# Second query unit and both key units of 384 tokens made between the last V rows, with 16 V rows on VectorE in the last two groups and another order of the decay chain

**Profile.** How to read it: one execution, slowest core, us unless ns; L and a number is a source line. 1 busy time by engine, 2 the same in 40 slices (tenths; PEclk the granted TensorE clock), 3 DMA queues, 4 the chain that set the end, 5 groups by cost and what they waited for, 6 DMA issues and landing times. The chain is left out here.

```text
span 3028.2 us, 26603 instructions
## 1 busy us (share of the span) xinstructions
PE 2637.7 (87%) x8945; PEld 1591.3 (53%) x8945; DVE 1517.2 (50%) x3312; ACT 612.9 (20%) x1291; POOL 1671.4 (55%) x1273
## 2 busy tenths in 40 slices
PE   8995998758768777777987898999999999999999
PEld 7653443323223222223434555678888854678887
DVE  6864656556565666555676545444415534221121
ACT  2221222112121122112221132321110123221100
POOL 5304666666666666666675648546665401156664
PEclk9997999979999999998998999999999999999999
DMA  6347999999999999999999955125436320122232
GB/s 204 112 134 291 369 385 347 368 355 367 370 369 385 359 387 362 368 373 371 356 402 338 384 164 183 66 98 179 148 99 216 115 69 28 44 91 95 95 105 85
DMA packets 329451, 729.49 MB, mean 241 GB/s; under 512 B 24981, under 2 KB 191811, under 8 KB 329347
## 3 DMA queue, kind: packets, MB, share of 16 engines
q0 software_dynamic: 150720, 549.52, 47.7%
q1 hardware_dynamic: 141186, 140.94, 14.5%
q10 hardware_dynamic: 37440, 37.75, 3.9%
HBM read 726.03 MB, written 2.10 MB: 240 GB/s over the span
## 5 line engine op out<-in xcount | busy, mean ns | idle before, releaser
L2711 DVE CUSTOM_DVE_ANT_0 arena<-arena,ps 128x1024 f32<-128x1024 f32 x508 | 613.9, 1216 | 261.8 <-DMA arena<-in_expert_u_dram,arena 170.3
L1022 PE MATMUL ps<-arena 128*128 128x512 f32 x1152 | 575.5, 630 | 176.6 <-DMA arena<-in_expert_v_dram,arena 80.8
L1631 POOL DMA_INDIRECT arena<-in_expert_u_dram,arena x508 | 482.7, 950 | 291.9 <-issue 148.1
L1022 PEld LDWEIGHTS ps<-arena 128*128 128x128 f32 x1152 | 215.7, 198 | 503.0 <-issue 318.7
L1022 PE MATMUL ps<-work,arena 128*128 128x512 f32 x776 | 385.9, 630 | 87.0 <-DMA work<-in_expert_v_dram,arena 46.8
L1631 POOL DMA_INDIRECT arena<-in_expert_v_dram,arena x308 | 290.8, 944 | 181.7 <-issue 89.3
L1599 POOL TENSOR_TENSOR wlo<-wring,whi_f 128x2048 fp32r<-128x2048 f32 (+1 forms) x60 | 302.9, 5048 | 22.6 <-DVE n_lo L2851 11.9
L1022 PEld LDWEIGHTS ps<-work,arena 128*128 128x128 f32 x776 | 145.0, 197 | 308.1 <-issue 188.6
L1593 POOL TENSOR_SCALAR whi_f<-wring 128x2048 fp32r<-128x2048 f32 (+1 forms) x60 | 125.4, 2090 | 285.8 <-DMA wring<-in_ffn_w_in_dram 169.3
L723 PE MATMUL ps<-n_hi,wlo 128*128 128x512 f32 x1024 | 255.1, 391 | 0.1
L1631 POOL DMA_INDIRECT work<-in_expert_v_dram,arena x204 | 195.7, 959 | 87.7 <-issue 51.2
(11 more groups left out here) (400 smaller groups left out, 3557.3 us busy)
## 6 DMA issues: line engine op xcount, KB each, us to landing
wring<-in_ffn_w_in_dram SPq DMA_DIRECT2D x44, 1024.0 KB
arena<-in_ada_w_dram ACTq DMA_DIRECT2D x24, 1024.0 KB, 5.5
wring<-in_ffn_w_out_dram SPq DMA_DIRECT2D x16, 1408.0 KB
wring<-in_gla_w_in_dram SPq DMA_DIRECT2D x16, 1024.0 KB
arena<-in_ada_w_dram POOLq DMA_DIRECT2D x12, 1024.0 KB, 5.9
work<-in_ada_w_dram ACTq DMA_DIRECT2D x12, 1024.0 KB, 5.3
wring<-in_w_in_dram SPq DMA_DIRECT2D x9, 1024.0 KB
wring<-in_w_q_dram SPq DMA_DIRECT2D x8, 1024.0 KB
```

Source lines behind the costliest of these rows:

```text
L1022: mm = e.matmul(ps[:, 6 + q, :], diag[:, k, :], slot_of(row_)[:, q * 512:(q + 1) * 512], start=first, stop=last)
L1631: e.indirect_dma_start(slot_of(row_), None, expert_u if kind == "u" else expert_v, bass.IndirectOffsetOnAxis(ap=idx_flat[:, n * TOPK + k:n ...
L2711: inc(e.tensor_tensor_reduce(slot_of(row_), slot_of(row_), ps[:, 4:6, :].rearrange("p a k -> p (a k)"), 1.0, 0.0, ALU.mult, ALU.add, dots[ ...
```

**Timings so far.**

| | before |
|---|---|
| time, median of 3 runs | 3039.62 us (3019.64 to 3051.65) |
| profiled execution | 3029.9 us, span 3028.2 us |
| TensorE busy (matmuls) | 2637.7 us, 87% |
| VectorE / ScalarE / GpSimd busy | 1517.2 / 612.9 / 1671.4 us |
| experts' V rows, TensorE (both groups of L1022) | 575.5 + 385.9 us busy |
| mean granted TensorE clock | 0.953 |

**Reference program.**

```python
# first block: experts. Each token picks 8 heads x 16 rows of expert_u and expert_v
act = gelu(einsum("td,tkd->tk", x, expert_u[idx])) * gates
h = h + einsum("tk,tkd->td", act, expert_v[idx])
h = h + (p @ w_pe) * sigmoid(rmsnorm(h, g_ple) @ w_pg)
x = rmsnorm(h, g_final)
# second block: mod = silu(c) @ ada_w + ada_b gives shift, scale and gate
proj = modulate(x, ...) @ gla_w_in          # q (512), k (512), v (1024), r (1024), glr (16)
log_a = log_sigmoid(glr @ w_gate + b_gate) / 16
b = cumsum(log_a)                           # within each chunk of tokens
attn = (q_i . (k_j * exp(b_i - b_j))) for j <= i;  o = attn @ v + (q * exp(b)) @ state
state = state * exp(b_last) + (k * exp(b_last - b))^T @ v
x = x + gate * ((rmsnorm(o) * silu(r)) @ w_out)
```

**Change tried.** The four value units made early are followed by three more: the second query unit (items 12 and 13) and both key units (items 14 to 17), each item 8 products of 384 columns, so `early_values` runs 16 rows longer, up to row 11 of the last group. Their weights are loaded then, and loaded again for the last 128 tokens, for which the three later units now have 128 columns each. VectorE takes 8 V rows in each of the last two groups in place of 6. In the decay chain the zeroing of PSUM comes earlier, and the differences and products for the keys of the state come behind the first two steps of scores. To make room, tiles of the stage are placed elsewhere. Cut to its core:

```diff
-SUMMED = 6
+SUMMED = 8
...
-        ON_DVE = {26: (1, 3, 6, 8, 11, 13), 27: (2, 6, 10, 14), 28: (11, 14), 29: (1, 3, 6, 8, 11, 13), 30: (1, 3, 6, 8, 11, 13),
+        ON_DVE = {26: (1, 3, 6, 8, 11, 13), 27: (2, 6, 10, 14), 28: (11, 14), 29: (1, 3, 6, 8, 11, 13), 30: range(0, TOPK, 2),
                   UNITS - 1: range(SUMMED)}
...
-        VALUES_SEEN = {28: range(0, 1), 29: range(1, 6), 30: range(6, 12)}
+        VALUES_SEEN = {28: range(0, 1), 29: range(1, 6), 30: range(6, 12), 31: range(12, 18)}
...
-            return [divmod(3 * at + q, DC) for q in range(3)] if 0 <= at < 32 else []
+            return [divmod(3 * at + q, DC) for q in range(3)] if 0 <= at < 48 else []
...
+        qsub = R.take(GLA_H, T)
+        amat = R.take(GLA_G, P)
...
-            e.wait_ge(S["gv_t"], FROM["gv_t"] + 9)
+            for q, past in enumerate((9, 12, 14)):
+                e.wait_ge(S["gv_t"], FROM["gv_t"] + past)
+                next_unit(gla_in, (1 + q) * UNIT, DC, UNIT)
+            e.wait_ge(S["gv_t"], FROM["gv_t"] + 16)
             near = ("v", UNITS - 1, TOPK - 3)
             e.wait_ge(sem_of(near), landed_in(near))
             next_unit(gla_in, 0, DC, UNIT)
...
             def early_values(item, k):
 
-                u, t = divmod(item, 3)
+                is_value = item < 12
+                t, j = item % 3, item % 2
...
+                if is_value:
+                    mm = e.matmul(ps[:, (2 + item) % 4, 0:UNIT], nT[:, k, t * P:(t + 1) * P],
+                                  held[3][:, k, :], start=(k == 0), stop=(k == DC - 1))
+                else:
+                    mm = e.matmul(ps[:, (2 + item) % 4, early], held[3][:, k, j * P:(j + 1) * P], nT[:, k, early],
+                                  start=(k == 0), stop=(k == DC - 1))
...
             for q in range(3):
-                unit(DC, nrhs, act)
+                w = slot(DC)
+                for j in range(2):
+                    b = 2 * ((st["u"] - 1) % 2) + j
+                    e.wait_ge(act.sem, act.value(3))
+                    for k in range(DC):
+                        mm = e.matmul(ps[:, b, late], w[:, k, j * P:(j + 1) * P], nT[:, k, late], start=(k == 0),
+                                      stop=(k == DC - 1))
+                    inc(mm, "chunk_done")
+                    act.add()
...
+                    bank = ps[:, (2 + item) % 4, :]
+                    if item < 12:
+                        inc(e.activation(gv_early[:, t, u * UNIT:(u + 1) * UNIT], bank[:, 0:UNIT], ACT.Copy), "gv_taken")
+                    elif item < 14:
+                        inc(e.activation(gq[:, 2 + item - 12, early], bank[:, early], ACT.Copy, scale=GLA_DK ** -0.5),
+                            "gv_taken")
+                    else:
+                        inc(e.activation(gk[:, item - 14, early], bank[:, early], ACT.Copy), "gv_taken")
...
+            own(e.memset(ps[:, 4:8, :], 0.0))
             need("glog_l", 1)
             need("consts", 3)
             own(e.tensor_tensor(gtmp, gb, gtmp2, ALU.subtract))
-            own(e.memset(ps[:, 4:8, :], 0.0))
...
-            own(e.tensor_tensor(gsubs(gtmp2), gbg[:, :, P - 1:P].to_broadcast([P, GLA_G, P]), gbg, ALU.subtract), "ew_ready")
...
-            need("ew_exp", 3)
-            own(e.tensor_tensor(gq, gq, gtmp, ALU.mult), "ew_done")
-            own(e.tensor_tensor(gtmp2, gtmp2, gk, ALU.mult), "kw_ready")
-            for i in range(8):
-                n = 16 * (i + 1)
-                need("dk_exp", i + 1)
-                own(e.tensor_tensor(kd_g(i % 2)[:, :, 0:n], kd_g(i % 2)[:, :, 0:n], gkg[:, :, 0:n], ALU.mult), "k_sub")
-                if i + 2 < 8:
-                    k_diff(i + 2)
+            k_scaled(0)
+            k_scaled(1)
+            own(e.tensor_tensor(gsubs(gtmp2), gbg[:, :, P - 1:P].to_broadcast([P, GLA_G, P]), gbg, ALU.subtract), "ew_ready")
+            for i in range(2, 8):
+                k_diff(i)
+                k_scaled(i)
+                if i == 2:
+                    need("ew_exp", 3)
+                    own(e.tensor_tensor(gq, gq, gtmp, ALU.mult), "ew_done")
+                    own(e.tensor_tensor(gtmp2, gtmp2, gk, ALU.mult), "kw_ready")
```

More of the change, by code:

```diff
@@ L269, in build @@
         pT_end = R.at
-        gv_early = arena[:, pT_end - 3 * D:pT_end].rearrange("p (t k) -> p t k", t=3)
+        gv_early = arena[:, ARENA - 3 * D:ARENA].rearrange("p (t k) -> p t k", t=3)
         gain_at = [(q, DC * UNIT + j * P) for q, n in ((0, 6), (1, 2)) for j in range(n)]
@@ L280, in build @@
         sg_early = row[:, :, early]
-        last_dg = keysT
-        dump = qT[:, 0:2, :].rearrange("p a k -> p (a k)")
+        last_dg = ring_low[:, 5, P:4 * P].rearrange("p (a k) -> p a k", k=P)
+        dump = ring_low[:, 7, :]
         dump_g = ring_low[:, 6, :]
-        sums_l = qT[:, 2, :]
+        sums_l = ring_low[:, 5, 4 * P:5 * P]
         ssq1, ssq2, ssq3 = sums_l[:, 0:1], sums_l[:, 1:5], sums_l[:, 5:9]
@@ L369, in sem_of @@
             return row_landed[places[row][0]]
+        gq, gk = [x.rearrange("p (h k) -> p h k", h=GLA_H) for x in (
+            keysT[:, :, :].rearrange("p a k -> p (a k)"), qT[:, :, :].rearrange("p a k -> p (a k)"))]
         R = Region()
-        gq = R.take(GLA_H, T)
-        gk = R.take(GLA_H, T)
+        qsub = R.take(GLA_H, T)
+        amat = R.take(GLA_G, P)
+        reset = amat[:, 0:4, :].rearrange("p a k -> p (a k)")
         gv_late = R.take(D)
@@ L384, in build @@
         gtmp2 = R.take(GLA_H, T)
[L386 to L391, removed]
+        whi_go = rounded_pair("whi_go", (gb_at, 0), DC * UNIT)
+        aslot1 = arena[:, ARENA - 3 * D - 2 * DC * UNIT:ARENA - 3 * D].rearrange("p (a k n) -> p a k n", a=2, k=DC)
+        R = Region(ARENA - 3 * D - 2 * DC * UNIT)
         kwt = R.take(GLA_G, P)
         state = R.take(GLA_H, GLA_DV)
[L394 to L397, removed]
+        keep = diag[:, 0, :]
+        elast = diag[:, 1, 0:GLA_G]
         def values_of(t, cols):
@@ L572, in _ @@
                 e.dma_start(wgate[32 * q:32 * q + 16, :], IN["gla_w_gate_2"][0]).then_inc(S["glr_in"], 16)
-            e.wait_ge(S["gv_t"], FROM["gv_t"] + 12)
+            e.wait_ge(S["gv_t"], FROM["gv_t"] + 18)
             next_unit(gla_in, UNIT, DC, UNIT)
@@ L1168, in early_values @@
             def early_values(item, k):
-                u, t = divmod(item, 3)
+                is_value = item < 12
+                t, j = item % 3, item % 2
                 if k == 0:
-                    if t == 0:
+                    if (t if is_value else j) == 0:
                         held[3] = slot(DC)
@@ L1176, in early_values @@
                         need("gv_taken", item - 3)
-                mm = e.matmul(ps[:, (2 + item) % 4, 0:UNIT], nT[:, k, t * P:(t + 1) * P],
-                              held[3][:, k, :], start=(k == 0), stop=(k == DC - 1))
+                if is_value:
[4 more added lines that the diff above has]
+                                  start=(k == 0), stop=(k == DC - 1))
                 if k == DC - 1:
@@ L1242, in first_q @@
                     act.add()
-            need("gv_taken", 12)
+            need("gv_taken", 18)
             first_q(0, early_q)
@@ L2041, in early_tokens @@
                     need("gv_t", item + 1)
-                    inc(e.activation(gv_early[:, t, u * UNIT:(u + 1) * UNIT],
-                                     ps[:, (2 + item) % 4, 0:UNIT], ACT.Copy), "gv_taken")
+                    bank = ps[:, (2 + item) % 4, :]
[6 more added lines that the diff above has]
+                        inc(e.activation(gk[:, item - 14, early], bank[:, early], ACT.Copy), "gv_taken")
             first_evac(0)
@@ L2072, in _ @@
             roots_next()
-            st["u"] += 8 + 10
+            st["u"] += 8 + 10 + 3
             for q in range(2):
@@ L2124, in _ @@
             inc(e.activation(gtmp2, gtmp2, ACT.Ln, bias=1.0), "glog_l")
-            q_or_k = (copy_to(gq, scale=GLA_DK ** -0.5), copy_to(gk))
-            for q in range(2):
+            for q, (dst, scale) in enumerate(((gq, GLA_DK ** -0.5), (gk, 1.0))):
                 for p in range(2):
+                    cols = slice(0, T) if q == p == 0 else late
                     for j in range(2):
@@ L2130, in _, with value_evac @@
                         e.wait_ge(done.sem, done.value())
-                        q_or_k[q](ps[:, 2 * (st["u"] % 2) + j, :], 2 * p + j).then_inc(evacs.sem, 1)
+                        e.activation(dst[:, 2 * p + j, cols], ps[:, 2 * (st["u"] % 2) + j, cols], ACT.Copy, scale=scale
+                                     ).then_inc(evacs.sem, 1)
                         evacs.add()
                     st["u"] += 1
+            def value_evac(u):
+                done.add(2)
+                e.wait_ge(done.sem, done.value())
+                e.activation(gv_late[:, u * UNIT:(u + 1) * UNIT], ps[:, 2 * (u % 2), 0:UNIT], ACT.Copy).then_inc(evacs.sem, 2)
+                evacs.add(2)
+            value_evac(0)
             need("dq_ready", 1)
@@ L2139, in _ @@
```

(19 more changed lines are left out.)

**Predicted.** GpSimd's 12 products were taken to end last and bound the stage: V rows ending 20 us later, less 13 us usable of the 31 saved, gives 7 us slower, 3046 us, range 3020 to 3064.

**Effect.** New time over old: 1.0063, so slower.

The changed kernel takes 3047.4 us (median of 20 runs, 3035.60 to 3072.92), the kernel before in the same comparison 3029.22 us (20 runs): ratio 1.0063, 95% interval 1.0044 to 1.0082, about 19 us slower. Its profiled execution took 3051.3 us, span 3049.7.

The account below looks back on a forecast made before the run.

Parts of the forecast that it names:

- The late units shrink from 41.2 to 10.3 us: Gated-attention stage: 48 late products go from 512 to 128 columns, 41.2 us to 10.3, so up to 31 us go.
- GpSimd, not TensorE, ends last, and holds the saving down to 13 us: Gated-attention stage: GpSimd's 12 products end last, at 1927.7 us before, so only 13 of the 31 us can be used.
- GpSimd's start moves by as much as the V rows' end: Behind the V rows: GpSimd's 12 products, started at 1778 us before, start 20 us later.
- The V rows end 20 us later: End of the V rows, 1747 us before: 39 products and 9 rows, 40 us, stand where 20 us stood.
- The last key unit's load may add little: Early units on TensorE: this load, asked for only when the second query unit is done, may add little; no size given.
- The named way to slower: Last V rows: three extra 1 MB loads queue with gathers, 15 to 25 us more, 3068 us; slower by over 1%: 0.10.

**Why the prediction was right in direction and range, and where it missed.**

Predicted were 3046 us, 7 us slower, in a range of 3020 to 3064; measured are 3047.4 us, but beside 3029.2 for the kernel before. The prediction started from 3039.6, the median of three runs of a kernel whose twenty runs lie between 3014 and 3052 us. The measured difference is 18 to 19 us (ratio 1.0063). So the hit on the absolute time is luck: the start was 10 us too high and the difference 11 to 12 us too small.

**The main cause** is two things at once. In front, the early query and key units made the last V rows end later: from the start of the last two groups to the end of the V rows 63.4 us before, 99.0 after. Behind, the work saved could not all be used: from the end of the V rows to the recurrence 193.6 us before, 178.0 after, because ScalarE waits for GpSimd's 12 products of the modulation before it writes the turned keys. 35.6 lost less 15.6 gained are 20 us. With the turned keys in a place of their own, so that this wait is gone, the second stretch is 159.4 us and the kernel is level with before (ratio 1.0002, 0.9972 to 1.0031); with seven eighths of the early query and key products left out it is level too (1.0000, 0.9974 to 1.0026); with both edits it is 0.9943 (0.9922 to 0.9964).

- *The late units shrink from 41.2 to 10.3 us.* Right: 11.3 us.
- *GpSimd, not TensorE, ends last, and holds the saving down to 13 us.* Right, and shown by a run: TensorE stood 12.2 us for it, the saving was 15.6 us, and moving the turned keys to a place of their own made it 34.2 (193.6 - 159.4). 29.9 of these are the late units' own time (41.2 - 11.3); whether the other order of the decay chain gave the rest, no run separates. The saving passed 13 us because GpSimd's products took 145.9 us in place of 149.6. GpSimd ended 177.1 us behind the V rows in each of the five traces of changed kernels that keep the wait, whatever happened in front; before it was 180.8.
- *GpSimd's start moves by as much as the V rows' end.* Right: 31.2 us lay between the two in both traces.
- *The V rows end 20 us later.* This is the step that failed, by its size: they end 33.5 us later on the clock of the two traces, 35.6 from the start of the last groups. The prediction counted TensorE's work from 1727.2 us, where it turned to the last V rows before: 39 products and 9 rows, 40 us, where 20 stood. The work was sized well, even a little high: before, 40 passes stood behind that moment, four a row, which are the ten rows that TensorE adds of the last group and none of the next-to-last; and in the changed kernel 36 products and 8 rows stand there, 37 us at the pace of the last rows' stretch (0.32 us for a pass of 384 columns, 0.43 for one of 512). But they took 53.2 us, to 1780.4. The other 16 are two terms that the sum put at nothing. TensorE stood still for 11.3 us: 7.5 for the weights of the first key unit, the rest in three gaps for which the trace shows no releaser. And its passes around the stops were slower: six took 4.0 us at a granted clock of 0.50, and the 40 behind the wait 15.3 us at a mean of 0.86, together some 4.5 us more than at that pace.
- *The last key unit's load may add little.* That held in this trace, where TensorE went from the first key unit into the last without a stop; it was the first key unit's load, which the sum left out, that took 17.0 us and held TensorE for 7.5. The ring of weights has two slots, so that load is asked for only when the fourth value unit is done. In the kernel with the turned keys in their own place, which is the same up to the V rows, TensorE stood 4.5 us for the last key unit's weights, and with one of every eight early products 8.5 and 9.3 us for the two key units. The named way to slower, that the loads queue with the gathers and TensorE waits for a key unit, 15 to 25 us more, is in part what happened; the last rows did not hold TensorE, which waited for none of them behind 1727 us.

Leaving out one of the two, the products or the loads, gave back only a part of this delay, both most of it. From the start of the last groups to the end of the V rows it was 63.4 us before and 99.0 in the changed kernel; 97.3 with one early weight load in place of three, 84.6 with one of every eight early products, and 69.7 with both cuts. The kernel with the turned keys in their own place, the same as the changed one up to there, took 90.7 us, so single traces differ by 8 us without a cause in the code, and the share of the weight loads beside all the products isn't settled.

The DMA share was 1.03 to 1.05 from 1726.7 to 1743.8 us, while that first load ran. The Trainium skill, "DMA: Bandwidth & Descriptors", section "Queues, rings and completion order", says that each DMA engine goes round the queues that have work, a packet at a time, so a load shares its engines with the gathers. The trace agrees so far as the 17.0 us beside the gathers stand against 5.3 us for 1 MB in the GLA stage; no run here shows the order of the packets.

Not settled: the stretch from the start of the last two groups to VectorE's last U product was 3.5 to 10 us longer in the traces of changed kernels than the 33.7 us before, and 2.5 longer with the V rows on VectorE as before. The early products aren't the cause: with seven eighths of them left out it was still 41 to 43 us in three traces. One load of the second query unit and VectorE's added rows both lie there; with one trace each, and no run without that load, they weren't told apart. Behind the recurrence's first matmul the seven traces of changed kernels took 2.0 to 3.9 us more than the 1087.7 us before; the half-speed start told below explains 1.6 of them where the wait is kept, and the rest is open.

**What to carry to other kernels.**

Work moved into a stretch with idle time fits only if the engine reaches it while idle and its data is there: count the idle time in the engine's own order, the loads at the speed of a stretch whose DMA engines are full (17.0 us for 1 MB here, 5.3 elsewhere), and each load from the moment at which its slot comes free. Before counting a gain, look for the engine that will end last once the path is shortened; here it was GpSimd, which had been done only 11 us earlier, and it counted only because two tiles shared their place. Of two causes that run side by side, undoing one shows little; undo both. And compare two traces of the same code before a difference between single traces is read: here they differed by 8 us.

**What was not expected.**

A wait cost twice. While TensorE stood for GpSimd its granted clock fell, and the recurrence began at half speed; windows of the changed kernel (from and to, us, then busy time and count of TensorE, its weight loads, VectorE, ScalarE and GpSimd, then granted clock, DMA share, GB/s):

```profile
1944.20:1958.30 14.10, 1.96 (x16) 1.72 (x16) 0.00 (x0) 0.71 (x2) 13.02 (x9) 0.69 0.29 96
1958.30:1963.50 5.20, 5.17 (x20) 4.73 (x21) 0.42 (x1) 4.41 (x6) 5.02 (x2) 0.53 0.01 3
1963.50:1978.60 15.10, 15.09 (x119) 14.43 (x117) 5.12 (x11) 7.26 (x16) 3.03 (x2) 1.00 0.01 2
```

TensorE was busy 2.0 of 14.1 us, then worked 5.2 us at a granted clock of 0.53, near 1.2 of 2.4 GHz, and at 1.00 from there on. From the recurrence's first matmul to the next norm's sums (L776) it took 22.8 us, against 21.2 before and 21.2 with the turned keys in their own place, where TensorE doesn't stand for GpSimd.

The semaphores of matmuls may come later than the records of the matmuls suggest. The last product of the fourth value unit stands ahead of 1713.2 us in TensorE's records; both the load of the first key unit (SyncE) and ScalarE's copy, which wait for it, came at 1726.69 us. What lay between isn't shown by the trace, but it matters: by an estimate from these rows, the 17.0 us of that load, begun at 1713.2, would have ended at 1730, ahead of the query unit's last pass (1736.3), and TensorE would not have stood for it.
